# Softmax denominators applied to the value sums of a whole group, and a token transform cut by output place modulo four, in a two-block transformer kernel

## The chip, the cores and the metric

One Trainium2 chip, one core. The metric is the device time of one launch in microseconds, the median of the runs of a kernel. The core has five engines with a queue of instructions each (TensorE = PE, VectorE = DVE, ScalarE = ACT, GpSimd = POOL, SyncE = SP), which run beside each other and wait for each other by semaphores.

## The reference

Two blocks run one after the other on 512 tokens of width 1024, all float32. The change touches the first block only. It has two layers; in layer 0 the 512 tokens (x) and 256 context tokens (ctx) go through the mixers, in layer 1 the 512 x tokens alone. A layer projects its input and feeds four mixers of 256 channels, whose outputs are joined and multiplied by `w_out`:

```
s = jnp.einsum('bqhgd,bkhd->bhgqk', qg, k) * ATTN_SCALE        # 4 query heads over 2 key heads, 768 keys
p = jax.nn.softmax(s, axis=-1)
o = jnp.einsum('bhgqk,bkhd->bqhgd', p, v)
...
uf = u.reshape(b, n, N_FOURIER_HEADS, FOURIER_HEAD_DIM)        # fourier mixer, 4 heads of 64
y = jnp.fft.fft2(uf, axes=(1, 3), norm='ortho').real           # over tokens and over the 64 channels
four = y.reshape(b, n, W_FOURIER) @ w_f
...
conv = silu(layer_norm(depthwise_conv31(glu))) @ w_pw          # and a pooling mixer
mix = jnp.concatenate([attn, four, conv, pool], axis=-1) @ w_o
```

## The kernel before

Activations lie with channels on the 128 partitions and tokens along the free axis. Almost all time goes into large products by weights, which TensorE does as three products of high and low parts. Between the input product `win` and the output product `wout` of each layer of the first block stands the **mixers stage**, some 130 us in layer 0 (about 136 to 273 us of the profiled execution) and 110 us in layer 1 (about 951 to 1062 us).

Its skeleton is attention, cut into pairs: 128 queries of the two heads that share a key head. Layer 0 has ten: pairs 0 to 3 (x queries, first key head), pair 4 (all ctx queries), 5 to 8 and 9 (the same for the second key head). Layer 1 has eight, 0 to 3 and 4 to 7. A **group** is what fills one set of value sums in the bank `MM` (printed as misc): it ends with pairs 3, 4, 8 and 9 in layer 0 (`pair_ends`), with 3 and 7 in layer 1. Per pair `i`:

- PE `scores(i)` writes the scores into banks `S` (L1216). DVE `tops(i)` takes the row maxima (L2604) and multiplies them by -0.125 (L2606). ACT `exps(i)` writes the exponentials into `W` and their sums (L1820). DVE `norms(i)` inverts the sums (L2613) and multiplies the exponentials by them in place (L2616).
- In pieces of 256 keys (three for an x pair, two for each of ctx's): PE `turn_probs` transposes four 128x128 blocks into the bank `M1` (L1228), ACT copies `M1` to `probs_t` (L1838), PE `weigh` adds their products with the values to `MM` (L1240). There is one `M1`, so the next turn waits for the copy.
- After a group: ACT `end` copies `MM` to the high operand of `wout` (L1828), DVE `end` forms the low operand (L2185), and only then may the next pair's first `weigh` overwrite `MM`.

PE runs `scores(i+1)` ahead of the pieces of pair `i`. The other mixers are laid between the pieces by a hand-written table, `BETWEEN`, with a place (pair, "a") ahead of `scores(i+1)` and (pair, piece) behind a turn. Its steps: the last panel (12) of `win`; `ft`, the channel transform of one block of 128 tokens (two float32 products of 256 columns into one of two banks `F`, L1149, copied out by ACT, L1788); `dft`, the token transform (per block of 128 tokens four products of 512 columns for x, L1161, 16 in all; 8 of 256 columns for ctx), copied out by ACT (L1795); `mean`, `square`, `sum`, `spread`, the layer norm of the convolution; and the small products `wf`, `pool`, `pointwise`.

The queue order of every engine is fixed by the program. DVE per pair: `norms(i)`, `tops(i+1)`, `between(i,"a")`, `end(i-1)`, `beside(i)` (pooling, convolution taps L2677), `between(i,c)`, `behind(i)` (modulation work on weights, L2344, for later stages). ACT per pair: `between(i,"a")`, `end(i-1)`, the copies with `between(i,c)`, `exps(i+1)`. Ahead of `tops(0)` DVE ends the preparation of queries and keys (three rope products per panel, L2335 to L2337), low parts of weights (L2175) and convolution taps. POOL forms low parts of weights, here `wlo` of the first panels of `wout` (L855), and is idle otherwise.

## Time and profile before

| | us |
|---|---|
| median of three runs (2194.21 to 2199.99) | 2199.31 |
| the profiled execution | 2195.83 |
| its span, first to last instruction | 2193.9 |
| mean granted TensorE clock | 0.989 |

The span is 1.93 us shorter than the execution's own time, and stays so whatever happens inside. The rows below come from that execution, in microseconds from the span's start. A releaser behind an arrow is the instruction that ended the idle time in front of the bracket.

### The profile page before, as it was taken

How to read it: one execution, taken by the hardware profiler on the slowest of the kernel's cores; microseconds unless marked ns; L12 is line 12 of the kernel's file. 1: busy time of each engine (PE TensorE's matmuls, PEld its weight loads, DVE VectorE, ACT ScalarE, POOL GpSimd, SP SyncE). 2: the span in 40 equal slices, each digit the busy share in tenths (PEclk: the TensorE clock that was granted, in tenths of full speed). 3: DMA queues.
4: the chain of work that ended last, by engine and by line, in shares of the span. 5: the costliest groups of instructions: out<-in, count | busy, mean ns of one | idle time of the engine just before them, and what ended most of it. 6: DMA issues, size and time to landing. Idle time of an engine off the chain costs nothing.

```text
span 2193.9 us, 27688 instructions
## 1 busy us (share of the span) xinstructions
PE 2116.8 (96%) x10852; PEld 1748.0 (80%) x10852; DVE 1310.5 (60%) x1897; ACT 841.4 (38%) x1362; POOL 639.7 (29%) x330
## 2 busy tenths in 40 slices
PE   9998899999999999989999999999999999999898
PEld 6885688989899998865778888877788888788656
DVE  5988587777787778997765522265231444532272
ACT  5334426414244244535452222242372222334552
POOL 0000003332223233200444444454234444323402
PEclk9999999999999999999999999999999999989999
DMA  8312141242423324222434232335223333311401
GB/s 329 111 56 94 68 154 39 70 142 90 132 87 102 120 82 139 87 82 91 131 94 151 79 114 86 99 94 152 69 69 95 97 98 98 92 55 57 139 1 58
DMA packets 68656, 219.56 MB, mean 100 GB/s; under 512 B 8112, under 2 KB 14000, under 8 KB 67376
## 3 DMA queue, kind: packets, MB, share of 16 engines
q1 hardware_dynamic: 66080, 212.08, 30.4%
q10 hardware_dynamic: 2448, 5.72, 0.8%
q8 instruction: 86, 1.41, 0.3%
q14 instruction: 42, 0.34, 0.0%
HBM read 210.17 MB, written 2.10 MB: 97 GB/s over the span
## 4 chain that ended last, share of the span: by engine, by line
PE 81%; DVE 10%; ACT 4%; issue 3%; POOL 1%; DMA 0%; POOLq 0%; DVEq 0%; ACTq 0%
PE prod L879 54%; PE prod L950 7%; PE misc L950 5%; DVE conv_acc L2677 2%; PE prod L1080 1%; PE misc L969 1%; PE prod L1161 1%; PE prod L1216 1%; PE prod L1129 1%; PE misc L1394 1%; PE misc L1067 1%; PE prod L1044 1%; POOL wlo L855 1%; PE misc L1240 1%; DVE stat L2604 1%
## 5 line engine op out<-in xcount | busy, mean ns | idle before, releaser
L855 POOL TENSOR_TENSOR wlo<-ring,whi 128x1024 fp32r<-128x1024 f32 (+4 forms) x232 | 493.7, 2128 | 1243.6 <-ACT whi L1491 1243.4
L879 PE MATMUL prod<-operand_hi,whi 128*128 128x512 f32 (+1 forms) x1416 | 507.4, 379 | 6.0 <-POOL operand_lo L824 3.4
L879 PE MATMUL prod<-operand_hi,wlo 128*128 128x512 f32 (+1 forms) x1416 | 501.1, 375 | 0.0
L879 PE MATMUL prod<-operand_lo,whi 128*128 128x512 f32 (+1 forms) x1416 | 500.4, 374 | 0.0
L1491 ACT ACTIVATE whi<-ring 128x1024 fp32r<-128x1024 f32 (+4 forms) x259 | 245.2, 947 | 498.0 <-PE prod L879 470.0
L879 PEld LDWEIGHTS prod<-operand_hi,whi 128*128 128x128 f32 x1416 | 253.7, 188 | 62.9 <-POOL operand_lo L824 5.8
L879 PEld LDWEIGHTS prod<-operand_hi,wlo 128*128 128x128 f32 x1416 | 253.3, 188 | 48.4
L879 PEld LDWEIGHTS prod<-operand_lo,whi 128*128 128x128 f32 x1416 | 253.3, 188 | 46.9
L879 PE MATMUL prod<-hidden_hi,whi 128*128 128x512 f32 (+1 forms) x528 | 188.3, 357 | 2.3 <-DVE hidden_lo L2479 0.9
L879 PE MATMUL prod<-hidden_lo,whi 128*128 128x512 f32 (+1 forms) x528 | 187.9, 356 | 0.0
L879 PE MATMUL prod<-hidden_hi,wlo 128*128 128x512 f32 (+1 forms) x528 | 186.7, 354 | 0.0
L838 POOL TENSOR_TENSOR wlo<-ring,whi 128x512 fp32r<-128x512 f32 x60 | 87.7, 1463 | 226.1 <-ACT whi L1583 226.1
L2398 DVE SCALAR_TENSOR_TENSOR resid<-prod,par,resid 128x512 f32<-128x512 f32 x120 | 75.5, 657 | 106.5 <-PE prod L879 105.1
L2344 DVE CUSTOM_DVE_ANT_0 mod_junk<-modw,silu_c,par 128x1024 bf16<-128x1024 f32 x68 | 125.6, 1847 | 0.7
L879 PEld LDWEIGHTS prod<-hidden_hi,whi 128*128 128x128 f32 x528 | 99.5, 189 | 19.9 <-DVE hidden_lo L2836 2.3
L879 PEld LDWEIGHTS prod<-hidden_hi,wlo 128*128 128x128 f32 x528 | 99.2, 188 | 14.8
L879 PEld LDWEIGHTS prod<-hidden_lo,whi 128*128 128x128 f32 x528 | 99.5, 188 | 13.8
L2677 DVE SCALAR_TENSOR_TENSOR conv_acc<-glu,par,conv_acc 128x798 f32<-128x798 f32 (+1 forms) x120 | 107.0, 934 | 1.3
L2344 DVE CUSTOM_DVE_ANT_0 modw<-modw,silu_c,par 128x1024 f32<-128x1024 f32 x68 | 102.0, 1499 | 0.0
L1583 ACT ACTIVATE whi<-ring 128x512 fp32r<-128x512 f32 x100 | 62.7, 627 | 82.2 <-PE prod L879 31.5
L2833 DVE TENSOR_TENSOR ffn_h<-ffn_silu,prod 128x512 f32<-128x512 f32 (+1 forms) x23 | 16.3, 710 | 111.2 <-PE prod L879 111.2
L950 PE MATMUL prod<-operand_hi,whi 128*128 128x384 f32 x240 | 80.2, 334 | 0.0
(443 smaller groups left out, 3660.5 us busy)
## 6 DMA issues: line engine op xcount, KB each, us to landing
ring<-in_w SPq DMA_DIRECT2D x226, 512.0 KB, 3.6
modw<-in_wmod SPq DMA_DIRECT2D x68, 512.0 KB, 3.7
ring<-in_w SPq DMA_DIRECT2D x32, 384.0 KB, 4.0
ring<-in_w SPq DMA_DIRECT2D x32, 320.0 KB, 2.9
mod_pair<-in_wpair SPq DMA_DIRECT2D x8, 1024.0 KB, 16.5
ring<-in_wmod SPq DMA_DIRECT2D x12, 512.0 KB, 4.3
dft<-in_dftx SPq DMA_DIRECT2D x8, 512.0 KB, 5.1
resid<-in_xt SPq DMA_DIRECT2D x4, 768.0 KB, 7.2
```

The lines of the kernel that those rows point to most:

```text
L838: nc.gpsimd.tensor_tensor(weight_slot(wlo, q, i), ring[PLACE["panel", j + of] % RING][:, at_:at_ + 512], weight_slot(whi, q, i).bitcast(F3 ...
L855: nc.gpsimd.tensor_tensor(wlo_of(j)[:, 0:w], ring[PLACE["panel", j] % RING][:, 0:w], whi_of(j)[:, 0:w].bitcast(F32), ALU.subtract).then_in ...
L879: mm = pe.matmul(G[b][:, t0:t0 + tn], w[:, k * P:(k + 1) * P], a[:, t0:t0 + tn], start=(i == 0 and q == 0), stop=(i == g.kc - 1 and q == 2))
L950: mm = pe.matmul(bank, w[:, k * P:(k + 1) * P], x[:, k, :], start=(idx in (0, 1, 3, 5) and k == 0 and t == 0), stop=(k == 3 and t == 2), s ...
L969: mm = pe.matmul(out[:, h * tb:h * tb + h], square[:, t:t + P], sel, start=(c == 0 and tb == 0), stop=(c == nchunks - 1 and tb == nb - 1), ...
L1044: pe.matmul(unit_bank(i, a)[:, 0:nk], QN[:, 2 * hp + a, P * qb:P * qb + P], KN[:, 2 * hp + a, 0:nk], start=True, stop=False)
L1067: mm = pe.matmul((M1, MM)[a][:, kb * P:NX], VO[:, kb, (2 * hp + a) * P:(2 * hp + a + 1) * P], dprobsT[a][:, PT_AT[kb]:PT_AT[kb] + NX - P * ...
L1491: nc.scalar.activation(whi_of(j)[:, 0:w], ring[PLACE["panel", j] % RING][:, 0:w], ACT.Copy).then_inc(hi_ready, 1)
L1583: nc.scalar.activation(weight_slot(whi, q, i), src, ACT.Copy).then_inc(w_hi, 1)
L2344: nc.vector.tensor_tensor_reduce((junk, w)[s][:, 0:DC * P], w[:, 0:DC * P], silu_c[:, 1024 * s:1024 * (s + 1)], 1.0, col, ALU.mult, ALU.ad ...
L2398: ins = nc.vector.scalar_tensor_tensor(X[:, p, t0:t0 + tn], G[b][:, t0:t0 + tn], pa(f"mod{l}")[:, col:col + 1], X[:, p, t0:t0 + tn], ALU.m ...
L2677: ins = nc.vector.scalar_tensor_tensor(o, glu[:, c, tap:tap + wide], w, o, ALU.mult, ALU.add)
```

## The change

**Softmax.** The exponentials are no longer multiplied by the inverse sums; `norms` is gone, and the first turn of a pair waits for the exponentials alone. The factor 0.125 goes into the query gain once, so the maxima come out negated from the reduction itself. `MM` gathers unscaled sums. When a group ends, DVE inverts its row sums (`invert_sums`, 128x8 or 128x4), ACT spreads each over 64 columns (`spread_inverse`, ahead of the pair's last copy), PE transposes that into `M1` (`turn_inverse`, 4 blocks for x and 2 for ctx, behind the last copy and ahead of the last `weigh`), ACT copies `M1` out (`copy_share`, behind `exps(i+1)`), DVE multiplies `MM` by it (`scale_weighed`, behind the next pair's `tops`), and ACT's `end` and DVE's `end` read the product. The next pair's first turn waits for `copy_share`, its first `weigh` for `scale_weighed`.

**Token transform.** Tokens that lie 256 and 128 apart are added and subtracted ahead of the channel transform: six POOL instructions in layer 0 (two of 128x2x256, four of 128x2x128) and four in layer 1 (two of each), in `fold_blocks`. Output places that leave the same remainder modulo four (two for ctx) then need only one block of 128 tokens. `ft` takes two products more each for blocks 2 and 3; `dft` has 16 products of 128 columns for x and 8 for ctx. In `BETWEEN` they stand at (2,"a") and (2,1) for x, eight at each, and at (3,"a") and (3,1) for ctx, four at each; the entries at (2,0), (3,0) and (4,"a"), and in layer 1 all of pair 3, are gone. The tables of the token transform shrink from six loads (four in layer 1) to two (one), and `smallw` grows from 768 KB to 1 MB per layer.

```
@@ BETWEEN, layer 0 (layer 1 the same at pair 2, and nothing but mean at pair 3)
-    (2, "a"): [("dft", 0, 0, 0), ("dft", 0, 0, 1)], (2, 0): [("dft", 0, 0, 2)], (2, 1): [("dft", 0, 0, 3)],
-    (3, "a"): [("dft", 0, 1, 0), ("dft", 0, 1, 1)], (3, 0): [("dft", 0, 1, 2)], (3, 1): [("dft", 0, 1, 3)],
-    (4, "a"): [("dft", 1, 0, 4), ("dft", 1, 0, 5), ("dft", 1, 1, 4), ("dft", 1, 1, 5)], (4, 1): [("mean", 0)],
+    (2, "a"): [("dft", 0, 0)], (2, 1): [("dft", 0, 1)],
+    (3, "a"): [("dft", 1, 0)], (3, 1): [("dft", 1, 1)],
+    (4, 1): [("mean", 0)],
@@ POOL, called ahead of the first panel of wout{l}
+            def fold_blocks(l):
+                u, done, q = PR[:, 0:2, :], FOLDS * l, 2 * P
+                pool.wait_ge(bank_free[BANK[GEMM[f"win{l}"].j0 + 9]], RANK[GEMM[f"win{l}"].j0 + 9])
+                pool.wait_ge(bank_free[BANK[GEMM[f"win{l}"].j0 + 10]], RANK[GEMM[f"win{l}"].j0 + 10])
+                fold(folds[:, :, 0:q], u[:, :, 0:q], u[:, :, q:2 * q], ALU.add)
+                fold(u[:, :, q:2 * q], u[:, :, 0:q], u[:, :, q:2 * q], ALU.subtract)
+                pool.wait_ge(folded, done + 2)
+                fold(u[:, :, 0:P], folds[:, :, 0:P], folds[:, :, P:q], ALU.add)
+                fold(u[:, :, P:q], folds[:, :, 0:P], folds[:, :, P:q], ALU.subtract)
+                if l == 0:
+                    fold(folds[:, :, q:q + P], u[:, :, NX:NX + P], u[:, :, NX + P:NT], ALU.add)
+                    fold(u[:, :, NX + P:NT], u[:, :, NX:NX + P], u[:, :, NX + P:NT], ALU.subtract)
@@ PE between: ft
+                            pe.wait_ge(folded, FOLDS * l + (4 if tb < 4 else 6))
...
+                                if tb in (2, 3):
+                                    pe.matmul(o, PR[:, a, 2 * P:3 * P], dftd, start=True, stop=False)
+                                    mm = pe.matmul(o, PR[:, a, 3 * P:4 * P], turned_by[TURN_OF[tb]], start=False, stop=True)
@@ PE between: dft
+                            for i in range((4, 2)[s]):
+                                tb, r = (4 + i, i) if s else (i, TURN_OF[i])
+                                for q in range(2):
+                                    mm = pe.matmul(F[:, 512 * a + r * P:512 * a + r * P + P],
+                                                   ftok[:, tb * 512 + a * 256 + q * P:tb * 512 + a * 256 + (q + 1) * P],
+                                                   dft[s][:, (2 * r + q) * P:(2 * r + q + 1) * P], start=(q == 0), stop=(q == 1))
@@ PE turn_probs, weigh, mixers
-                        pe.wait_ge(pair_probs, before + i + 1)
+                        pe.wait_ge(pair_exp, 2 * (before + i) + 2)
+                    if c == 0 and i - 1 in ends:
+                        pe.wait_ge(share_copied, ended(i - 1))
...
-                        pe.wait_ge(operand_lo, ops + order["end", i - 1] + 1)
+                        pe.wait_ge(weighed_scaled, ended(i - 1))
...
+                def turn_inverse(i):
+                    pe.wait_ge(inverse_spread, ended(i))
+                    pe.wait_ge(pair_copied, chunk_base(l, i + 1))
+                    for b in range(ends[i][2] // P):
+                        mm = pe.transpose(M1[:, b * P:(b + 1) * P], shares[ended(i) % 2][:, b * P:(b + 1) * P], ident)
+                    mm.then_inc(inverse_turned, 1)
@@ ACT mixers
                 def end(i):
                     if i in ends:
                         h, q0, qn = ends[i]
-                        act.wait_ge(pair_weighed, chunk_base(l, i + 1))
-                        nc.scalar.activation(XH[:, h // 2, q0:q0 + qn], MM[:, 0:qn], ACT.Copy).then_inc(operand, 1)
+                        act.wait_ge(weighed_scaled, ended(i))
+                        nc.scalar.activation(XH[:, h // 2, q0:q0 + qn], shares[ended(i) % 2][:, 0:qn], ACT.Copy).then_inc(operand, 1)
@@ DVE mixers
+                        nc.vector.tensor_reduce(stat[:, 8 + u:8 + u + nq], S[:, 1024 * a:1024 * a + nq * nk].rearrange("p (b t) -> p b t", b=nq),
+                                                AX.X, ALU.max, negate=True).then_inc(pair_negmax, 1)
...
                 for i in range(len(pairs)):
-                    norms(i)
+                    invert_sums(i)
                     if i + 1 < len(pairs):
                         tops(i + 1)
                     between(i, "a")
+                    scale_weighed(i - 1)
                     end(i - 1)
```

The first piece is POOL's queue at the start of the program's `wout0` work, before and then after. `wlo` with ring and whi are low parts of a weight panel, proj is `PR` and work_82 the spare tile `folds`.

```order
L855 TENSOR_TENSOR wlo_58<-ring_52,whi_56 128x1024 [waits hi_ready]
L855 TENSOR_TENSOR wlo_59<-ring_53,whi_57 128x1024 [waits hi_ready]
L855 TENSOR_TENSOR wlo_59<-ring_54,whi_57 128x1024 [waits hi_ready,lo_ready]
L855 TENSOR_TENSOR wlo_58<-ring_55,whi_56 128x1024 [waits hi_ready]
L855 TENSOR_TENSOR wlo_59<-ring_53,whi_57 128x1024 [waits hi_ready,lo_ready]
```

```order
L894 TENSOR_TENSOR wlo_58<-ring_52,whi_56 128x1024 [waits hi_ready]
L894 TENSOR_TENSOR wlo_59<-ring_53,whi_57 128x1024 [waits hi_ready]
L862 TENSOR_TENSOR work_82<-proj 128x2x256 [waits bank_free1,bank_free0]
L862 TENSOR_TENSOR proj<-proj 128x2x256
L862 TENSOR_TENSOR proj<-work_82 128x2x128 [waits folded]
L862 TENSOR_TENSOR proj<-work_82 128x2x128
L862 TENSOR_TENSOR work_82<-proj 128x2x128
L862 TENSOR_TENSOR proj<-proj 128x2x128
L894 TENSOR_TENSOR wlo_59<-ring_54,whi_57 128x1024 [waits hi_ready,lo_ready]
L894 TENSOR_TENSOR wlo_58<-ring_55,whi_56 128x1024 [waits hi_ready]
```

The six foldings stand ahead of the two low parts of layer 0's `wout` (ring_54 and ring_55).

The second piece is ACT's queue in layer 0 from the exponentials of pair 4 to those of pair 5, before and then after. probs_t is the copy of turned probabilities, operand_hi the high operand of `wout`, misc is `M1` or `MM`.

```order
L1820 ACTIVATE work_76,stat<-prod,stat 128x256 [waits pair_negmax]
L1820 ACTIVATE work_76,stat<-prod,stat 128x256
L1795 ACTIVATE proj<-prod 128x256 [waits dft_used] x2
L1828 ACTIVATE operand_hi<-misc 128x512 [waits pair_weighed]
L1838 ACTIVATE probs_t_83<-misc 128x512 [waits pair_weighed,pair_turned]
L1838 ACTIVATE probs_t_84<-misc 128x512 [waits pair_weighed,pair_turned]
L1820 ACTIVATE work_77,stat<-prod,stat 128x768 [waits pair_negmax,pair_turned]
```

```order
L1884 ACTIVATE work_76,sums<-prod,stat 128x256 [waits pair_negmax]
L1884 ACTIVATE work_76,sums<-prod,stat 128x256
L1905 ACTIVATE shares_128<-misc 128x512 [waits inverse_turned]
L1893 ACTIVATE operand_hi<-shares_128 128x512 [waits weighed_scaled]
L1918 ACTIVATE probs_t_83<-misc 128x512 [waits pair_weighed,pair_turned]
L1899 ACTIVATE shares_127<-inverse 128x256 [waits inverse_ready]
L1918 ACTIVATE probs_t_84<-misc 128x512 [waits pair_weighed,pair_turned]
L1884 ACTIVATE work_77,sums<-prod,stat 128x768 [waits pair_negmax,pair_turned]
```

The copy to operand_hi stays ahead of the first copy of pair 4, and what it waits for is DVE's product where it was PE's last sum of pair 3.

The third piece is DVE's queue around the end of the same group (pair 3), after; before, the same stretch has the two reductions each followed by a scaling, the products of `norms(4)` ahead of them, and the low operand reading misc.

```order
L2695 RECIPROCAL inverse<-sums 128x8 [waits pair_exp]
L2685 TENSOR_REDUCE stat<-prod 128x2 [waits pair_scores]
L2685 TENSOR_REDUCE stat<-prod 128x2
L2767 SCALAR_TENSOR_TENSOR conv_acc<-glu,par,conv_acc 128x798 [waits conv_tick] x8
L2695 RECIPROCAL inverse<-sums 128x4 [waits pair_exp]
L2685 TENSOR_REDUCE stat<-prod 128x1 [waits pair_scores]
L2685 TENSOR_REDUCE stat<-prod 128x1
L2702 TENSOR_TENSOR shares_128<-misc,shares_128 128x512 [waits pair_weighed,share_copied]
L2266 TENSOR_TENSOR operand_lo<-shares_128,operand_hi 128x512 [waits operand,weighed_scaled]
```

The product that scales the group (L2702) stands behind eight convolution taps and both reductions of pair 5.

## Rows read from the trace of the kernel before

**Rows 1.** The page: shares of the chain that ended last.

```profile
PE 81%; DVE 10%; ACT 4%; issue 3%; POOL 1%; DMA 0%; POOLq 0%; DVEq 0%; ACTq 0%
```

**Rows 2.** Chain of waits, layer 1's entry: start us, us, engine, tile, line.

```profile
964.17 2.95 DVE conv_acc L2677
...
967.93 0.75 DVE conv_acc L2677
```

**Rows 3.** Timeline, DVE, layer 0's entry: start, us, instruction xcount, idle before in brackets.

```profile
138.02 1.23 DVE L2175 TENSOR_TENSOR wlo<-ring,whi 128x1024 fp32r<-128x1024 f32 x1
...
141.22 5.01 DVE L2677 SCALAR_TENSOR_TENSOR conv_acc<-glu,par,conv_acc 128x798 f32<-128x798 f32 x5
146.78 0.96 DVE L2604 TENSOR_REDUCE stat<-prod 128x1 f32<-128x768 f32 x1 [0.56 <-PE prod L1216]
```

**Rows 4.** Timeline, ACT, layer 0: the copy-out that frees the foldings' input.

```profile
136.16 0.81 ACT L1882 ACTIVATE proj<-prod 128x768 f32<-128x768 f32 x1 [7.38 <-PE prod L879]
```

**Rows 5.** Timelines, POOL, both entries.

```profile
147.25 2.40 POOL L855 TENSOR_TENSOR wlo<-ring,whi 128x1024 fp32r<-128x1024 f32 x1 [116.76 <-ACT whi L1491]
...
964.16 2.40 POOL L855 TENSOR_TENSOR wlo<-ring,whi 128x1024 fp32r<-128x1024 f32 x1 [56.39 <-ACT whi L1491]
```

**Rows 6.** Groups by form, POOL: busy us, mean ns, idle before.

```profile
L824 POOL TENSOR_TENSOR operand_lo<-work,operand_hi 128x512 fp32r<-128x512 f32 x8 | 10.4, 1296 | 28.9 <-ACT work L1552 23.2 <-ACT operand_hi L1549 5.7
...
L855 POOL TENSOR_TENSOR wlo<-ring,whi 128x256 fp32r<-128x256 f32 x8 | 6.7, 841 | 9.9 <-ACT whi L1491 9.8
```

**Rows 7.** Timeline, DVE, layer 1's entry.

```profile
953.40 1.01 DVE L2734 SCALAR_TENSOR_TENSOR proj<-proj,par,prod 128x768 f32<-128x768 f32 x1
...
968.60 0.95 DVE L2604 TENSOR_REDUCE stat<-prod 128x1 f32<-128x768 f32 x1
```

**Rows 8.** Timelines, PE, both entries.

```profile
145.18 1.56 PE L1216 MATMUL prod<-proj 64*128 64x512 f32 x8
...
152.06 1.13 PE L1216 MATMUL prod<-proj 64*128 64x512 f32 x4
...
971.87 2.93 PE L1216 MATMUL prod<-proj 64*128 64x512 f32 x8 [3.90 <-ACT work L1820]
```

**Rows 9.** A stretch: us, busy us of five engines, granted clock, DMA share, GB/s.

```profile
972.00:975.00 3.00, 3.00 (x9) 1.32 (x10) 0.79 (x3) 0.00 (x0) 0.00 (x0) 0.50 0.00 0
```

**Rows 10.** Timelines, PE: a half of the x token transform, and 128-column float32 products.

```profile
172.80 3.70 PE L1161 MATMUL prod<-dft,fourier_tok 128*128 128x512 f32 x8
...
2076.50 0.60 PE L1044 MATMUL prod<-k_nope,q_nope 128*128 128x128 f32 x4
2077.04 0.49 PE L1049 MATMUL prod<-k_rope,resid 64*128 64x128 f32 x4
```

**Rows 11.** Groups by form, PE, 136 to 273 us: the token transform's two forms.

```profile
L1161 PE MATMUL prod<-dft,fourier_tok 128*128 128x512 f32 x32 | 15.1, 605 | 0.0
...
L1161 PE MATMUL prod<-dft,fourier_tok 128*128 128x256 f32 x16 | 3.7, 386 | 0.0
```

**Rows 12.** Chain of waits, layer 0, end of the first group.

```profile
178.04 0.97 DVE stat L2604
...
204.75 0.69 DVE operand_lo L2185
...
205.58 0.66 PE misc L1240 x8
```

**Rows 13.** Timeline, DVE, the same stretch.

```profile
188.70 0.16 DVE L2613 RECIPROCAL stat<-stat 128x1 f32<-128x1 f32 x1
...
190.16 0.68 DVE L2604 TENSOR_REDUCE stat<-prod 128x2 f32<-128x512 f32 x1
190.87 0.17 DVE L2606 TENSOR_SCALAR stat<-stat 128x2 f32<-128x2 f32 x1
...
202.63 0.96 DVE L2604 TENSOR_REDUCE stat<-prod 128x1 f32<-128x768 f32 x1 [0.80 <-PE prod L1216]
```

**Rows 14.** Timeline, ACT, the same stretch.

```profile
201.41 0.59 ACT L1828 ACTIVATE operand_hi<-misc 128x512 fp32r<-128x512 f32 x1
```

More of the change, by code:

```diff
@@ L281, in chunk_base, with sum_column @@
     return (28 if l else 0) + sum(len(pieces(pair)) for pair in pairs1(l)[:i])
+def sum_column(l, i, qb, a):
+    return 8 * sum(e < i for e in pair_ends(l)) + 2 * (pairs1(l)[i][1] % NX // P + qb) + a
 def pair_ends(l):
@@ L302 @@
     (1, "a"): [("ft", 0), ("ft", 1)], (1, 0): [("ft", 2)], (1, 1): [("ft", 3)],
-    (2, "a"): [("dft", 0, 0, 0), ("dft", 0, 0, 1)], (2, 0): [("dft", 0, 0, 2)], (2, 1): [("dft", 0, 0, 3)],
-    (3, "a"): [("dft", 0, 1, 0), ("dft", 0, 1, 1)], (3, 0): [("dft", 0, 1, 2)], (3, 1): [("dft", 0, 1, 3)], (3, 2): [("mean", 0)],
+    (2, "a"): [("dft", 0, 0)], (2, 1): [("dft", 0, 1)],
+    (3, 2): [("mean", 0)],
     (4, "a"): [("square",), ("wf", 0, 1)], (4, 0): [("sum", 0)],
@@ L340, in mix_ops @@
     return len(mix_order(l))
+FOLDS = 6
+TURN_OF = (0, 2, 1, 3)
 SQUARE_AT = (1, 4, 5, 6, 7, 0, 2, 3)
@@ L843, in _ @@
                     j, w = g.j0 + p, g.kc * P
+                    if g.name[:4] == "wout" and p == 0:
+                        fold_blocks(int(g.name[4]))
                     if p == (4 if g.name in ("fin10", "eqk") else 2) and g.name in SPLIT_LOW:
@@ L1115, in mixers, with ended @@
                 ops, before, nb, fb = OPS[f"mix{l}"], 10 * l, width // P, 6 * l
+                def ended(i):
+                    return 4 * l + sorted(ends).index(i) + 1
                 reader = [(bank_free[0], RANK[g.j0 + 12])] * 2
@@ L1268, in mixers @@
                         between(i, c)
+                    if i in ends:
+                        turn_inverse(i)
                     weigh(i, c)
@@ L1777, in mixers, with ended @@
                 pairs, ends, nb, fb, before = pairs1(l), pair_ends(l), width // P, 6 * l, 10 * l
+                def ended(i):
+                    return 4 * l + sorted(ends).index(i) + 1
                 wide = ACC_W if l == 0 else NX
@@ L1789, in between @@
                                                  ACT.Copy).then_inc(ft_copied, 1)
-                        elif kind == "dft" and step[3] in (3, 5):
-                            _, s, a, _ = step
+                        elif kind == "dft":
+                            _, s, a = step
                             t0, tn = segs[s]
@@ L1835, in mixers @@
                         at = chunk_base(l, i) + c
+                        if c == len(pieces(pairs[i])) - 1:
+                            spread_inverse(i)
                         act.wait_ge(pair_turned, at + 1)
@@ L1841, in mixers @@
                         exps(i + 1)
+                    copy_share(i)
                 end(len(pairs) - 1)
@@ L2638, in _ @@
             dve.wait_ge(par_landed, 16)
+            for l in range(2):
+                nc.vector.tensor_scalar(pa(f"qg{l}"), pa(f"qg{l}"), 0.125, None, ALU.mult).then_inc(q_scaled, 1)
             for c in range(1, DC):
@@ L3097, in dft_tables @@
     for nn in (NX, NC):
-        a = 2 * np.pi * (np.outer(np.arange(nn), np.arange(nn)) % nn) / nn
+        r = nn // P
+        a = 2 * np.pi * (np.outer(np.arange(P), np.arange(nn)) % nn) / nn
         s = 1.0 / np.sqrt(nn * 64.0)
-        t = np.stack([np.cos(a) * s, np.sin(a) * s], axis=1)
-        out.append(t.reshape(nn // P, P, 2 * nn).astype(np.float32))
+        t = np.stack([np.cos(a) * s, np.sin(a) * s], axis=1).reshape(P, 2, P, r)
+        out.append(t.transpose(0, 3, 1, 2).reshape(P, 2 * nn).astype(np.float32))
     a = 2 * np.pi * (np.outer(np.arange(64), np.arange(64)) % 64) / 64
-    d = np.zeros((2, 64, 2, 2, 64))
-    for b in range(2):
-        d[b, :, 0, b] = np.cos(a)
-        d[b, :, 1, b] = -np.sin(a)
-    return out[0], out[1], d.reshape(P, 256).astype(np.float32)
+    cos, sin = np.cos(a), np.sin(a)
+    d = np.zeros((3, 2, 64, 2, 2, 64))
+    for i, (first, second) in enumerate(((cos, -sin), (-sin, -cos), (sin, cos))):
+        for b in range(2):
+            d[i, b, :, 0, b] = first
+            d[i, b, :, 1, b] = second
+    return out[0], out[1], d.reshape(3, P, 256).transpose(1, 0, 2).reshape(P, 768).astype(np.float32)
 def rope_tables():
```

109 lines of the change are left out of this document (65 added, 44 removed).

## The prediction

> **What bounds the kernel now.** I read the page's chain first. It lies on PE for four fifths of the span [rows 1], but that is an average: most of it are the large weight products, which the change does not touch. What the change is worth is decided inside two stages of 137 and 111 us, so I read the chain and the timelines there. Three places matter; the reader should look at each for the engine that is waited for.
>
> At the entry of layer 1 DVE has no gap. Its convolution taps run up to the first reduction at 968.60 [rows 2, 7], and PE, out of work, waits 3.90 for the exponentials that follow [rows 8]. In layer 0 the entry has a little slack: DVE waits 0.56 for the scores, and PE still has its panel until `scores(1)` at 152.06 [rows 3, 8].
>
> At the first group end of layer 0 the chain is on DVE when it starts (178.04) and when it ends (204.75), and PE's first value product of pair 4 then starts at 205.58, released by DVE's low operand [rows 12]. Between these, PE's own fillers fit almost exactly into DVE's work: DVE waits only 0.80 for `scores(5)` [rows 13]. So PE and DVE are about equally long there, and a cut of one alone is paid only up to the other.
>
> **The foldings at the entry of layer 0.** Their input is free at 136.97 [rows 4]. No row has this instruction; the nearest are POOL's 128x512 two-input subtraction at 1.30 and its 128x256 one at 0.84 [rows 6]. I take these: two of the first size and four of the second are 2 x 1.30 + 4 x 0.84 = 5.96. The low part of `wout` that now stands behind them takes 2.40 [rows 5]. Before, POOL stood idle up to it. Now 8.36 us of POOL work lie beside DVE's low part, rope products and taps from 138.02 on, all of which read two tiles in SBUF [rows 3]. What that does is shown by one pair of rows: POOL's 2.40 at 964.16 [rows 5] begins with a DVE tap at 964.17, and this tap takes 2.95 where the next but one takes 0.75 [rows 2]. It lost 2.20 of 2.40, or 0.92 of POOL's time. By that the taps end 8.36 x 0.92 = 7.7 later; 0.56 is covered by the old wait, so `tops(0)` starts 7.1 later, at 153.9. From there to `scores(1)` layer 1 needs 971.87 - 968.60 = 3.27 [rows 7, 8], less two scalings of 0.17 [rows 13] that fall away. So `scores(1)` starts at about 156.8 instead of 152.06: **+4.8** (bounds: 0 if nothing collides, +5.5 if all 8.36 are lost).
>
> The Trainium skill, "SBUF — State Buffer", section "Who interferes with whom", speaks against this placing: a DVE instruction with two SBUF inputs and a GpSimd instruction that reads SBUF share one port pair, it is an exclusive lock, and the loser "fully blocks". The trace agrees up to 0.20 of 2.40 us. By the rule the loss would be the whole 8.36 and the term +5.5; the sum below goes by the row.
>
> PE then stands still for almost 5 us. In layer 1, behind 3.90 of idle time, the granted clock is 0.50, the lower level of 1.2 GHz [rows 9], and `scores(1)` takes 2.93 instead of 1.56 [rows 8]. The same here: **+1.5** with a little for the next turn (bounds 0 to 3).
>
> **Token transform, layer 0.** A 256-column product is 3.7 / 8 = 0.46 [rows 11]; four more in `ft`: **+1.9**. A 128-column one: four records take 2077.04 - 2076.50 = 0.54, so a product of two records 0.27 [rows 10]. Eight of them replace 3.70 ahead of `scores(3)` [rows 10]: 2.2 - 3.7 = **-1.5**. The rest of the gain, which is most, falls between `scores(3)` and the first group end: 11.1 of x and 3.7 of ctx products less 8 + 8 of 0.27, or 10.5 of PE work. It meets the DVE chain.
>
> **First group end.** From `tops(3)` to the low operand DVE takes 204.75 - 178.04 = 26.71 [rows 12]. Off this go `norms(3)` and `norms(4)`, 1.46 each, from 188.70 to 190.16 [rows 13], six scalings of 0.17, and the 0.80 of waiting, since PE is now early; two reciprocals of 0.16 come in. That is 2.92 + 1.02 + 0.80 - 0.32 = 4.4, and scaling `MM` can start 22.3 after `tops(3)`. Taken alone that would be -4.4. But ACT's copy to the high operand now waits for this product, and it stands in ACT's queue ahead of the first copy of pair 4's pieces. That copy has to free `M1` before PE can turn the second piece, and behind that turn stands the value product. Behind the 0.69 of the scaling (the low operand of [rows 12] as its price) so come 0.59 [rows 14], a copy of the same shape and 0.59, and a turn of some 0.6, with 0.1 of latency: 22.3 + 2.6 = 24.9 against 205.58 - 178.04 = 27.5 [rows 12]. **-2.6**. PE loses 10.5 of work and gains 4, so about 6 become idle time at the second turn of pair 4, and the products behind it (value product, `mean`) start at the lower clock: **+1.5** by the same row (0 to 3).
>
> **Rest of layer 0.** At the second group end the same order costs the two copies, 1.2, less what the shorter `tops` return: **+1.0**, and **+0.5** of clock, bounds 0 to 1.5. `norms(7)` and the scalings ahead of later turns: **-0.8** (half of 1.46, since ACT's copies are next late). Groups 8 and 9 end where nothing hides it: one spread of 0.59, four turns of 0.13 and two more: **+1.3**. Table loads and the copies out of `F` cost nothing: they land or run while PE is in other pieces; without that cover a copy would be 0.6.
>
> Sum of layer 0: 4.8 + 1.5 + 1.9 - 1.5 - 2.6 + 1.5 + 1.0 + 0.5 - 0.8 + 1.3 = **+7.6**.
>
> **Layer 1.** Foldings of 2 x 1.30 + 2 x 0.84 = 4.28, starting as DVE enters 952. One of them can pass beside the instruction at 953.40, which reads a PSUM bank [rows 7] (1.0); of the rest 0.92 is lost, and two scalings fall away: 3.0 - 0.3 = **+2.7** (bounds +0.6 to +4). The low part at 964.16 collided already and is no new cost; the clock there is low already. `ft` **+1.9**, first half of `dft` **-1.5**. The second half then stands at one place where there were two of 1.85; the turn that lost its filler waits 0.8 for its copy: **-0.7**. At pair 3 7.4 of filler go; `scores(4)` then waits for the exponentials, and turns for copies, so I count 5.4 of it: **-5.4**. The group end gives back **+2.0**, by ACT's order as above but with no taps ahead of the scaling; a further wait for clock **+0.5** (0 to 2). The last end has the transposes, 0.5, and 0.3 of its chain in the open, less 0.4 of scalings: **+0.4**. Sum 2.7 + 1.9 - 1.5 - 0.7 - 5.4 + 2.0 + 0.5 + 0.4 = **-0.1**.
>
> **Rivals.** *The foldings do not collide*, because they fall into DVE's issue gaps or run faster than their neighbours. For it: DVE's wait of 0.56 and the PSUM-reading instruction; against it, the tap at 964.17. Then +4.8 and +1.5 go in layer 0 and 3.0 in layer 1: 7.5 - 9.3 = -1.8, 2197.5 us.
>
> *The handovers cost more*: at each of the six group ends ACT and PE stop behind DVE's product and PE restarts at the lower clock. It decides where PE's idle time ahead of the restart is like the 3.90 of [rows 8]. At 1.5 each that is 9, of which 2.5 are counted: +14, 2213 us. For it: the fillers that separated these waits are gone. Against: four of the ends have DVE work that is short.
>
> *PE is the bound throughout*, as the page's 81% has it. Then all removed PE work counts: in layer 0 15.1 + 3.7 [rows 11], less 24 x 0.27 = 6.5, plus 1.9 of `ft` and 12 turned blocks of 0.135, 1.6: -8.8; in layer 1 -15.1 + 4.3 + 1.9 + 1.1 = -7.8. Together -16.6, **2182.7 us**, on the other side. It decides if DVE's path to a group end shrinks by as much as PE's; by the rows it shrinks by 4.4 of 10.5. It would also need the foldings to be free.
>
> **How the numbers follow.** The sum is +7.6 - 0.1 = +7.5: the profile after would be 2195.83 + 7.5 = 2203.3. That execution lies 3.5 below the median of the runs shown, so against the median it is 2199.31 + 7.5 = 2206.8, rounded 2207. A measurement of this kernel tells some 0.3%, 6.6 us, from no change, so the edges are 2192.7 and 2205.9. Chances: the forecast 0.53, with 2201 to 2212 by its bounds; no collision 0.22 (2195 to 2201); dearer handovers 0.12 (2212 to 2216); PE-bound 0.13 (2180 to 2194). Range 2195 to 2214, which leaves out the PE-bound case and some of the dear one. Slower by over 0.3%: 0.12 and two thirds of the forecast, 0.46; faster 0.12; within, 0.42. The forecast's middle lies just beyond the edge.
>
> **What would show it.** Right: DVE taps at 138 to 150 us of two to three times their length beside POOL rows, `tops(0)` of layer 0 at about 154, `scores(1)` at 157 with a granted clock near 0.5; an idle PE of 5 to 7 us ahead of the second turn of pair 4, released by ACT. Wrong: normal taps beside the foldings; foldings far from 1.3 and 0.84; a first `weigh` of pair 4 that comes without idle time; scores after the idle time at 1.5.

## The result and the profile after

The changed kernel takes 2202.61 us (median of 13 runs, 2198.97 to 2206.85), the kernel before 2199.21 (13 runs, 2194.21 to 2201.20). The ratio is 1.0020, with a 95% interval of 1.0011 to 1.0029: slower, by 2.4 to 6.4 us, and within the 0.3% that the prediction named. The forecast of 2207 had the sign and overrated the size: +7.5 was forecast, +3.4 lies between the medians.

Below "wout" of a layer is taken at its second panel, the first PE work behind the last value product. "Layer 0" is the time from `scores(0)` to that panel, 132.8 us in the changed kernel (145.92 to 278.71) and 125.2 before (145.18 to 270.40); "layer 1" the same, 92.6 (970.67 to 1063.27) and 95.2 (962.78 to 1058.00). What happens ahead of `scores(0)` is in neither. In layer 1 a part of the change lies there: the foldings start at 957.97, PE's last small products ahead of `scores(0)` wait 4.19 for DVE, where they waited 3.15 before, and `scores(0)` comes 2.0 later.

```profile
961.38 1.54 PE L1073 MATMUL prod<-con,work 128*128 128x128 f32 x6 [4.19 <-DVE proj L2825]
```

So for layer 1 I also count from the small products one step earlier (950.86, before 945.01), ahead of the foldings: 112.4 in the changed kernel, 113.0 before.

The page of the changed kernel: busy time, and the shares of the chain. The shares hardly move [rows 1]. PE is busy for 7.7 us less (2116.8 before); that is busy time at whatever clock, so stretches at a lower clock hide a part of the products that are gone.

```profile
PE 2109.1 (96%) x10888; PEld 1753.2 (80%) x10888; DVE 1287.9 (59%) x1799; ACT 847.0 (38%) x1374; POOL 654.5 (30%) x340
...
PE 79%; DVE 10%; ACT 5%; issue 3%; POOL 1%; DMA 1%; SPq 0%; POOLq 0%; DVEq 0%; ACTq 0%
```

The entry of layer 0, timelines of DVE and POOL (start, us, instruction, count), to be laid beside [rows 3, 5]:

```profile
138.77 2.10 DVE L2256 TENSOR_TENSOR wlo<-ring,whi 128x1024 fp32r<-128x1024 f32 x1
140.80 1.77 DVE L2416 TENSOR_TENSOR work<-work,sinT 128x512 f32<-128x512 f32 x1
...
143.75 1.11 DVE L2418 TENSOR_TENSOR proj<-proj,work 128x512 f32<-128x512 f32 x1
144.79 8.11 DVE L2767 SCALAR_TENSOR_TENSOR conv_acc<-glu,par,conv_acc 128x798 f32<-128x798 f32 x5
152.81 1.82 DVE L2685 TENSOR_REDUCE stat<-prod 128x1 f32<-128x768 f32 x2
```

```profile
137.87 1.93 POOL L862 TENSOR_TENSOR work<-proj 128x512 f32<-128x512 f32 x1 [107.26 <-ACT proj L1963]
139.75 2.27 POOL L862 TENSOR_TENSOR proj<-proj 128x512 f32<-128x512 f32 x1
...
147.99 2.97 POOL L894 TENSOR_TENSOR wlo<-ring,whi 128x1024 fp32r<-128x1024 f32 x1 [1.10 <-ACT whi L1549]
```

Five taps take 8.11 instead of 5.01, the low part 2.10 instead of 1.23, the three rope products behind it 1.77, 1.11 and 1.11 where each takes 0.69 before. From `scores(0)` to `tops(0)` it is now 152.81 - 145.92 = 6.89, before 1.60: DVE is 5.3 later. POOL is held up too: its first two foldings take 1.93 and 2.27, where e1 below has 1.29 for each.

The first group end of layer 0, timelines of PE, DVE and ACT. [rows 12 to 14] answer to them; `mean` is the product of conv_acc with con, `sum` the small products of con with glu, `wf` the product at 215.00. First PE before, then the changed kernel.

```profile
203.86 0.66 PE L1228 MATMUL misc<-con,work 128*128 128x128 f32 x4 [0.69 <-ACT probs_t L1838]
...
206.16 2.95 PE L1174 MATMUL prod<-conv_acc,con 128*128 128x512 f32 x8
...
219.67 4.18 PE L969 MATMUL prod<-con,glu 128*128 128x1 f32 x24
```

```profile
155.72 1.56 PE L1262 MATMUL prod<-proj 64*128 64x512 f32 x8 [2.84 <-ACT work L1884]
...
178.25 2.05 PE L1209 MATMUL prod<-dft_x,fourier_tok 128*128 128x128 f32 x16
...
205.69 1.11 PE L1276 MATMUL misc<-con,work 128*128 128x128 f32 x4 [6.27 <-ACT probs_t L1918]
206.74 1.12 PE L1288 MATMUL misc<-probs_t,vtok 128*64 128x128 f32 x8
207.79 5.15 PE L1220 MATMUL prod<-conv_acc,con 128*128 128x512 f32 x8
...
223.37 1.11 PE L1276 MATMUL misc<-con,work 128*128 128x128 f32 x4 [3.46 <-ACT probs_t L1918]
...
225.46 5.28 PE L1008 MATMUL prod<-con,glu 128*128 128x1 f32 x24
```

```profile
181.91 1.82 DVE L2685 TENSOR_REDUCE stat<-prod 128x1 f32<-128x768 f32 x2 [3.72 <-PE prod L1262]
...
203.81 0.68 DVE L2702 TENSOR_TENSOR shares<-misc,shares 128x512 f32<-128x512 f32 x1
```

```profile
204.52 0.63 ACT L1893 ACTIVATE operand_hi<-shares 128x512 fp32r<-128x512 f32 x1 [6.81 <-DVE shares L2702]
205.06 0.58 ACT L1918 ACTIVATE probs_t<-misc 128x512 f32<-128x512 f32 x1
```

Read them from DVE to PE. The scaling ends at 204.5. ACT has stood 6.81 for it, copies the product to the high operand and only then makes the copy that was held up behind it. PE has stood 6.27 for that copy (0.69 before) and turns the second piece in 1.11 instead of 0.66; `mean` behind it takes 5.15 instead of 2.95. The stretch view (us, busy us of PE, PEld, DVE, ACT and POOL, granted clock, DMA) shows the clock at its lower level of 1.2 GHz through it:

```profile
205.00:208.00 3.00, 2.31 (x13) 1.65 (x14) 2.75 (x4) 2.10 (x5) 0.00 (x0) 0.50 0.00 0
208.00:212.00 4.00, 4.00 (x6) 1.98 (x7) 0.36 (x2) 1.20 (x4) 0.00 (x0) 0.50 0.43 131
```

In layer 1 the group end is the same in small: PE waits 2.00 at the second turn of pair 4 and, from a third turn on, runs at the lower clock.

```profile
979.26 1.99 PE L1262 MATMUL prod<-proj 64*128 64x512 f32 x8 [3.39 <-ACT work L1884]
...
1027.00 0.66 PE L1276 MATMUL misc<-con,work 128*128 128x128 f32 x4 [2.00 <-ACT probs_t L1918]
...
1029.06 1.12 PE L1276 MATMUL misc<-con,work 128*128 128x128 f32 x4 [0.75 <-ACT probs_t L1918]
```

### The profile page after: what moved, and what is told of

Read it like the earlier page. It is cut to its first block, busy times and chain, and to the rows that moved or that the text cites. A ratio compares the mean times of both kernels' runs of the same rounds, so it can differ in the third digit from the quotient of the medians.

```text
span 2200.9 us, 27706 instructions
## 1 busy us (share of the span) xinstructions
PE 2109.1 (96%) x10888; PEld 1753.2 (80%) x10888; DVE 1287.9 (59%) x1799; ACT 847.0 (38%) x1374; POOL 654.5 (30%) x340
## 4 chain that ended last, share of the span: by engine, by line
PE 79%; DVE 10%; ACT 5%; issue 3%; POOL 1%; DMA 1%; SPq 0%; POOLq 0%; DVEq 0%; ACTq 0%
PE prod L918 53%; PE prod L989 7%; PE misc L989 5%; DVE conv_acc L2767 3%; PE prod L1119 1%; PE misc L1008 1%; PE prod L1171 1%; PE misc L1276 1%; PE prod L1262 1%; PE misc L1452 1%; PE misc L1106 1%; PE misc L1288 1%; POOL wlo L894 1%; PE prod L1083 1%; ACT whi L1549 1%
## 5 line engine op out<-in xcount | busy, mean ns | idle before, releaser
L989 PE MATMUL prod<-operand_hi,wlo 128*128 128x384 f32 x240 | 80.3, 334 | 0.0
```

Source lines behind the costliest of these rows:

```text
L989: mm = pe.matmul(bank, w[:, k * P:(k + 1) * P], x[:, k, :], start=(idx in (0, 1, 3, 5) and k == 0 and t == 0), stop=(k == 3 and t == 2), s ...
```

## The experiments

Each ratio is against runs of the kernel before on the same chip at the same time (their median lay between 2197.4 and 2199.2), with its 95% interval. The last two columns are the stage lengths defined above, from each kernel's profile; a second number is from a second profile. e2, e5, e6 and e9 rest on 5, 6, 4 and 6 runs, the others on 10 to 13. The layer 1 column counts from `scores(0)` and so leaves out by how much this itself comes later: 2.0 in the changed kernel, e3, e4 and e8, 0.8 in e10.

| kernel | median, us | ratio | layer 0 | layer 1 |
|---|---|---|---|---|
| before | 2199.2 | 1 | 125.2, 126.4 | 95.2, 95.2 |
| changed | 2202.6 | 1.0020 (1.0011 to 1.0029) | 132.8, 133.4 | 92.6, 90.0 |
| e1 foldings behind the low part | 2200.3 | 1.0014 (1.0006 to 1.0023) | 129.9 | 94.8 |
| e2 softmax part alone | 2208.8 | 1.0049 (1.0037 to 1.0061) | 133.0 | 98.7 |
| e3 transform part alone | 2199.1 | 1.0006 (0.9998 to 1.0015) | 129.6 | 90.9 |
| e4 ACT's copy behind | 2194.8 | 0.9998 (0.9987 to 1.0009) | 126.1 | 89.4 |
| e5 = e1 and e4 | 2192.7 | 0.9971 (0.9959 to 0.9982) | 123.2 | 91.3 |
| e6 = e5 and taps moved | 2176.8 | 0.9899 (0.9884 to 0.9914) | 117.8 | 84.5 |
| e7 = e2 and ACT's copy behind | 2196.6 | 0.9990 (0.9980 to 0.9999) | 125.8 | 94.1 |
| e8 changed, PE kept busy | 2202.8 | 1.0018 (1.0009 to 1.0027) | 131.5 | 93.6 |
| e9 before, taps moved | 2206.7 | 1.0037 (1.0024 to 1.0049) | 135.2 | 96.4 |
| e10 = e6 without the softmax part | 2196.6 | 0.9991 (0.9981 to 1.0000) | 128.6 | 93.1 |

**e1: foldings behind the low part of wout's first panel.**

```
-                    if g.name[:4] == "wout" and p == 0:
-                        fold_blocks(int(g.name[4]))
...
                     nc.gpsimd.tensor_tensor(wlo_of(j)[:, 0:w], ...).then_inc(lo_ready, 1)
+                    if g.name[:4] == "wout" and p == 0:
+                        fold_blocks(int(g.name[4]))
```

> The changed kernel with one thing moved: POOL's foldings stand behind the low part of wout's first panel instead of ahead of it, so they run while DVE reduces scores out of PSUM or waits. Port theory (DVE's entry work loses most of POOL's time): in layer 0 the taps ahead of tops(0) go back to about 5.0 us for five (8.1 in the changed kernel), tops(0) starts about 5 us earlier, scores(1) about 3 us earlier; in layer 1 between 0 and 1.5 us come back, since the low part collides there already and some foldings then meet the last taps. Sum -3 to -4.5: 2198.1 to 2199.6 us against the changed kernel's 2202.6. Rival (the entry is set by the chain of semaphores, or by the order of POOL's queue, and the longer taps are only a sign): no change, 2202 to 2203.

Timelines of DVE and POOL in layer 0:

```profile
141.54 5.01 DVE L2767 SCALAR_TENSOR_TENSOR conv_acc<-glu,par,conv_acc 128x798 f32<-128x798 f32 x5
146.96 1.82 DVE L2685 TENSOR_REDUCE stat<-prod 128x1 f32<-128x768 f32 x2 [0.41 <-PE prod L1262]
```

```profile
149.78 1.29 POOL L862 TENSOR_TENSOR work<-proj 128x512 f32<-128x512 f32 x1
...
153.77 0.72 POOL L862 TENSOR_TENSOR work<-proj 128x256 f32<-128x256 f32 x1
```

The five taps are back at 5.01, `tops(0)` starts 1.61 behind `scores(0)` as before, and layer 0 is 2.9 shorter. A folding without a neighbour takes 1.29 or 0.72; the row for the small ones (0.84) was too high. In layer 1 the foldings now meet the last taps, five of which take 7.70 against 6.09 in the kernel before; counted from ahead of the foldings layer 1 is 112.5, as long as the changed kernel's 112.4.

The ratio falls by 0.0006, 1.3 us, less than expected, and the two intervals overlap; that the foldings lengthen DVE's work rests on the durations, not on this ratio.

**e2 and e3: the two parts apart.** The diff is the change's own, one part of it each.

> The kernel before with the softmax part alone (unscaled value sums, one scaling per group); the token transform and its fillers are those of before, nothing is folded. Forecast's theory (the softmax part frees DVE, PE keeps its fillers, so it has no idle time that lowers the clock): at the first group end of layer 0 -1 to -2, later ends +1.3, shorter tops and no norms -1, layer 1 about -1; sum -2 (0 to -4), 2195 to 2199 us against 2199.2. Rival (the handover at the group ends is dear by itself, since ACT and PE stop behind DVE's product whatever PE has to do): +2 to +5, 2201 to 2204.

> The kernel before with the token transform's part alone (foldings on POOL, short products, new places of the fillers); softmax as before, with norms. Forecast's theory (entries +2.9 and +1.5 by the port; ft +1.9 a layer; the 10.5 us of PE work that go meet a DVE chain that stays as long, so PE waits 7 to 9 us ahead of the first value product of pair 4 and restarts at the lower clock): layer 0 +3 to +6, layer 1 -2 to 0; sum +2 to +5, 2201 to 2204 us. Rival (PE is the bound, the removed products count in full where nothing else changes): -12, 2187 us.

The softmax part alone, PE at the first and second group end of layer 0:

```profile
207.00 0.66 PE L1244 MATMUL misc<-con,work 128*128 128x128 f32 x4 [3.08 <-ACT probs_t L1884]
...
208.18 4.63 PE L1188 MATMUL prod<-conv_acc,con 128*128 128x512 f32 x8
...
223.24 1.12 PE L1244 MATMUL misc<-con,work 128*128 128x128 f32 x4 [3.47 <-ACT probs_t L1884]
```

My theory fell here: with all its fillers PE still stands 3.1 and 3.5 ahead of the second turns, and `mean` takes 4.63 instead of 2.95; and the softmax part costs +10.8 us by itself, more than the rival said. The transform part alone, PE at the same place:

```profile
193.59 0.66 PE L1260 MATMUL misc<-con,work 128*128 128x128 f32 x4 [3.73 <-DVE work L2650]
...
209.03 4.11 PE L1206 MATMUL prod<-conv_acc,con 128*128 128x512 f32 x8
```

It gives +1.3, with an interval that includes no change, and is far from the -12 of a kernel bound by PE: where products are gone PE waits for `norms` (3.73), and `mean` takes 4.11. The two parts together are +4.4 where their sum would be +12. By these rows both leave PE waiting and at the lower clock at the same group end, and in the changed kernel it waits there once; that this is the whole difference was not tried apart.

**e4: ACT's copy of the group behind the next pair's second copy.**

```
-                    end(i - 1)
                     for c in range(len(pieces(pairs[i]))):
...
                         nc.scalar.activation(probs_t[at % 3][:, :], M1[:, :], ACT.Copy).then_inc(pair_copied, 1)
+                        if c == 1:
+                            end(i - 1)
```

> The changed kernel with one thing moved: ACT's copy of a scaled group to the high operand stands behind the next pair's second copy of turned probabilities instead of ahead of its first. Queue theory (that copy, waiting for DVE's product, holds up M1): the second turns of pairs 4 and 5 in layer 0 and of pair 4 in layer 1 come at once (0.7 of waiting instead of 6.3, 3.5 and 2.0), the value products behind them 1.2 us earlier each; sum -2.5 to -4, 2198.5 to 2200 us. Rival (the value product waits for the scaling anyway and what is late is the scaling and the clock): -0.5 to -1.5, 2201 to 2202.

PE at the same group ends:

```profile
199.20 0.66 PE L1276 MATMUL misc<-con,work 128*128 128x128 f32 x4 [0.69 <-ACT probs_t L1917]
203.73 1.12 PE L1288 MATMUL misc<-probs_t,vtok 128*64 128x128 f32 x8 [3.87 <-DVE shares L2703]
204.78 4.72 PE L1220 MATMUL prod<-conv_acc,con 128*128 128x512 f32 x8
...
219.09 0.66 PE L1288 MATMUL misc<-probs_t,vtok 128*64 128x128 f32 x8 [1.28 <-DVE shares L2703]
```

The second turn comes at once, the wait is now for the scaling itself, and at the second group end 1.28 is left of 3.46. The ratio falls by 0.0022, 4.8 us, more than expected. Layer 0 is 6.7 shorter: 2.1 up to `mean`, 2.8 from there to `sum`, 1.8 from `sum` to `scores(7)`, and nothing behind that. By my estimate two pairs of copies of some 1.2 are 2.4 of it and the rest is PE at the upper instead of the lower clock (the second turns 0.66 for 1.11, `sum` 3.15 for 5.28).

**e7: the same move in the softmax part alone.**

> The softmax part alone, with ACT's copy of a scaled group behind the next pair's second copy. Queue theory (what the softmax part costs by itself, +10.8, is ACT's copy holding up M1 and the clock that falls in that wait): most of it goes, ratio 0.999 to 1.001, 2195 to 2199.5 us. Rival (the cost is the added chain itself: spread, transposes, copy, scaling): only the two copies go, ratio 1.003 to 1.004, 2204 to 2206.

```profile
205.58 0.66 PE L1256 MATMUL misc<-probs_t,vtok 128*64 128x128 f32 x8 [0.68 <-ACT probs_t L1883]
206.17 2.95 PE L1188 MATMUL prod<-conv_acc,con 128*128 128x512 f32 x8
```

The whole +10.8 goes, and 0.1% beyond. So what the softmax part costs is where one copy per group end stands in ACT's queue, with the waits and the lower clock that follow from it. All the rest of the part, the spread, transposes and scaling that come in and the `norms` that go, is together no loss.

**e8: PE kept busy ahead of the second turn of pair 4.** Six products that nobody reads fill the wait; `mean` overwrites their result.

```
                         between(i, c)
+                        if l == 0 and (i, c) == (4, 0):
+                            claim(0, 1)
+                            for _ in range(6):
+                                pe.matmul(F[:, 0:512], dftd[:, 0:P], smallw[:, 0:512], start=True, stop=True)
```

> The changed kernel with six float32 products of 512 columns that nobody reads (5.6 us of PE work) between the first and second turn of pair 4 in layer 0, where PE stands still for 6.27. Clock theory (PE's idle time there puts it on the lower clock, and that lies on the path): the second turn, the value product and mean run at the upper clock (0.66, 0.66 and 2.95 instead of 1.11, 1.12 and 5.15), wf comes 3 us earlier, 2199 to 2200 us. Rival (the path there is DVE's, the slow products cost nothing): no change, 2202; or the filler delays the turn: +0.5 to +2.

```profile
200.58 5.32 PE L1328 MATMUL prod<-smallw 128*128 128x512 f32 x12
207.02 0.65 PE L1276 MATMUL misc<-con,work 128*128 128x128 f32 x4 [1.12 <-ACT probs_t L1922]
207.61 0.66 PE L1288 MATMUL misc<-probs_t,vtok 128*64 128x128 f32 x8
208.20 2.95 PE L1220 MATMUL prod<-conv_acc,con 128*128 128x512 f32 x8
```

At the place the clock theory holds: turn, value product and `mean` take 0.65, 0.66 and 2.95 for 1.11, 1.12 and 5.15. From `scores(3)` to `wf` it is 213.22 - 181.56 = 31.66, in the changed kernel 215.00 - 180.23 = 34.77, so 3.1 of layer 0 was the lower clock there, and it stays won to the end of the layer. The time doesn't show it: 1.0018 beside the 1.0020 of the changed kernel, 2202.8 us where 2199 to 2200 were expected. In this profile, of the slowest of the ten executions, a stretch at the lower clock lies behind `scores(1)` (2.49 long) that the changed kernel's first profile doesn't have, and layer 1 is 1.0 longer. Whether the 3.1 shows in the whole time this run does not decide.

**e5 and e6: both moves, and taps moved into DVE's waits.** The changed kernel's DVE waits 9.14 ahead of `tops(2)` of layer 0.

```
-                    conv_taps(((25, 30, 35, 40, 45, 50), (25, 35, 45, 53, 57, 62))[l][p - 5])
+                    conv_taps(((25, 30, 35, 40, 45, 50), (25, 35, 45, 53, 57, 57))[l][p - 5])
...
-                    if l == 0 and i < 5:
-                        conv_taps((52, 52, 54, 62, 62)[i])
+                    if i < 5:
+                        conv_taps(((60, 60, 62, 62, 62), (62, 62, 62, 62, 62))[l][i])
```

> Both moves at once on the changed kernel: foldings behind the first low part of wout, ACT's copy of a scaled group behind the next pair's second copy. If the two costs are independent (one at the entries, one at the group ends), the changes of ratio add: 1.0020 - 0.0006 - 0.0022 = 0.9992, some 2195.6 us beside 2197.4 of the kernel before. If an earlier entry is eaten up by the wait at the first group end, the entry's part vanishes: 0.9998.

> As e5, and convolution taps of DVE moved into its idle time: in layer 0 eight taps from beside pair 3 to beside pair 0, in layer 1 the last five taps from ahead of tops(0) to beside pair 0. If the group end of layer 0 is bound by DVE (eight taps of 1.05 stand between tops(4) and the scaling), scaling comes some 8 us earlier, PE's idle time of 6 ahead of pair 4's products goes, and with it the low clock: -6 to -9 in layer 0; in layer 1 scores(1) comes 3 to 4 us earlier. Sum -9 to -13 against e5, 2183 to 2187 us. If PE or ACT is the bound at these places: 0 to -3.

e6, DVE and PE in layer 0:

```profile
158.25 12.79 DVE L2768 SCALAR_TENSOR_TENSOR conv_acc<-glu,par,conv_acc 128x798 f32<-128x798 f32 x10
...
197.17 0.68 DVE L2703 TENSOR_TENSOR shares<-misc,shares 128x512 f32<-128x512 f32 x1
```

```profile
169.40 0.66 PE L1276 MATMUL misc<-con,work 128*128 128x128 f32 x4
...
198.00 0.66 PE L1288 MATMUL misc<-probs_t,vtok 128*64 128x128 f32 x8 [0.68 <-ACT probs_t L1917]
198.58 2.95 PE L1220 MATMUL prod<-conv_acc,con 128*128 128x512 f32 x8
```

e5 is a little better than the sum of e1 and e4 (0.9971 for 0.9992), by about as much as the intervals together allow. e6 is the version that beats both kernels: -1.0%, 2176.8 us. The scaling no longer has eight taps ahead of it. With ACT's copy moved alone (e4) PE still waited 3.87 for the scaling; now it waits 0.68, for the copy of the piece itself, and `mean` takes 2.95 again. The two edits of taps, one in each layer, were not tried apart. It gains 0.72% on e5, 15.8 us, more than the 9 to 13 expected.

**e9 and e10: are these the taps alone?** e9 is the kernel before with only that edit; e10 is e6 with the softmax part undone.

> The kernel before with nothing but e6's move of convolution taps (eight from pair 3 to pair 0 in layer 0, five from ahead of tops(0) to pair 0 in layer 1). If e6's gain is the taps' alone, the same 0.7% comes here: 2184 us. If it needs the room that the change makes on DVE (9 us of waiting ahead of tops(2) where the kernel before has 5.4 with norms in between) and the PE work that it removes: layer 0 +1 to +3, since norms(1) comes later and PE's fillers are as long as DVE's work, layer 1 -3 to -5; sum -4 to 0, 2195 to 2199 us.

> The transform part alone (softmax with norms as before), with the foldings behind the low part and e6's taps; e6 without the softmax part. If the softmax part earns its chain once ACT's copy stands behind: this is slower than e6 by 0.2 to 0.5%, ratio 0.992 to 0.995. If its gain is used up by the four more handovers: same as e6, 0.990.

e9, DVE and PE in layer 0:

```profile
157.44 12.80 DVE L2677 SCALAR_TENSOR_TENSOR conv_acc<-glu,par,conv_acc 128x798 f32<-128x798 f32 x10
```

```profile
171.75 1.12 PE L1228 MATMUL misc<-con,work 128*128 128x128 f32 x4 [5.25 <-DVE work L2616]
```

Neither expectation held for e9: it is slower by 0.37%. Ten taps stand ahead of `norms(1)`, and the first turn of pair 1 waits 5.25 for it and then takes 1.12 instead of 0.66; layer 1, for which -3 to -5 was expected, has a wait of 4.31 at the same turn and is 1.2 longer. With the softmax part that turn waits for ACT alone, and in e6 it follows `scores(2)` without a wait (169.40, 0.66 long). e10 says the same from the other side: without the softmax part e6 loses 0.92%, more than the 0.2 to 0.5 expected. On the kernel before, the taps' move is a loss; the large gain comes only with the softmax part, and the softmax part by itself is no loss only once ACT's copy is out of the way (e2, e7).

**e11 and e12: second profiles of both kernels.**

> The kernel before once more, for a second profile. If its first profile (2195.8, 3.4 under the median of its runs) was a lucky one by where the clock fell, this one has stretches at the lower clock at other places outside the mixers stages, or more of them, each worth about 1.7 us, and the same times inside these stages within 0.5 us. If the stages themselves vary, they differ by more.

> The changed kernel once more, for a second profile: inside the two mixers stages the same as in its first within 0.5 us (layer 0 132.8 from scores(0) to the second panel of wout, layer 1 92.6), outside them stretches at the lower clock that come and go.

The second profiled execution of before took 2197.91, of the changed kernel 2202.33. Inside the stages not everything was the same within 0.5: layer 0 of before is 1.2 longer, layer 1 of the changed kernel 2.6 shorter. The clearest case is `scores(1)` of the changed kernel, with the same wait of 2.84 ahead of it in both profiles:

```profile
154.67 2.93 PE L1262 MATMUL prod<-proj 64*128 64x512 f32 x8 [2.84 <-ACT work L1884]
```

2.93 here, 1.56 in the first profile (155.72, above). The second profile was taken on chip 12; which chip gave the first is not on record. But the second is not the lower in clock throughout: in it `scores(1)` of layer 1, behind a wait of 3.34, takes 1.56, where the first has 1.99 behind 3.39 (979.26, above).

```profile
981.33 1.56 PE L1262 MATMUL prod<-proj 64*128 64x512 f32 x8 [3.34 <-ACT work L1884]
```

The stretch views around `scores(1)` of layer 0, in the second profile and in the first:

```profile
154.00:158.00 4.00, 3.33 (x10) 1.65 (x11) 0.35 (x1) 0.62 (x2) 0.00 (x0) 0.50 0.00 0
```

```profile
155.00:158.00 3.00, 2.28 (x14) 1.44 (x15) 0.67 (x1) 0.76 (x3) 0.00 (x0) 1.00 0.00 0
```

## Why the prediction was right, and where it was off

**Where the time goes.** The mechanisms of layer 0 were right in the main; that their sum is right to a tenth was luck. The sum was +7.6; the stage is 132.8 - 125.2 = 7.6 longer in the first pair of profiles and 7.0 in the second. Counted from `scores(0)`, the changed kernel is 3.1 later at `scores(3)` (forecast 6.7), 0.9 later at `mean` (4.1) and 7.6 later at the end. So the way to `scores(3)` was priced 3.6 too high, and what lies behind `mean` 3.2 too low: 6.7 for 3.5.

**The collision at the entry: mechanism right, size too large.** `tops(0)` came 5.3 later, not 7.1, and `scores(1)` 2.9 (9.80 behind `scores(0)` instead of 6.88), not 4.8. The term that failed is the share of POOL's time that DVE loses. I took 0.92 from one pair of rows in which POOL began first. Here low part, rope products and taps lost some 5.9 of the 7.9 that POOL's work takes by itself (2 x 1.29, 4 x 0.72, 2.40), 0.75; the 7.9 in place of my 8.36 is the smaller part of the miss. The starts look like turns of whole instructions: beside foldings of 1.29 the low part lost 0.87 and the first rope product 1.08, beside foldings of 0.72 the next two lost 0.42 each. Each loss is 0.2 to 0.4 less than the folding takes by itself; in the row of 0.92 it was 0.20 of 2.40, which weighs less. That the taps are normal without POOL beside them (e1) shows the collision. By the Trainium skill's rule of the exclusive lock ("SBUF — State Buffer", "Who interferes with whom"), as I read it, DVE would have lost the whole 7.9. This trace agrees with it in kind and not in the amount; the words "fully blocks" stand there with DVE's two-port modes, while of two SBUF inputs it says that they contend.

**The clock at the entry.** +1.5 was neither right nor wrong: absent in the first profile, there in the second (2.93 for 1.56), where it made `scores(3)` 2.8 later.

**Token transform.** Right: 16 records of 128 columns take 2.05, I had 2.16; from `scores(1)` to `scores(3)` it is 0.1 longer, forecast +0.4.

**The first group end.** Right, and to a tenth: from `tops(3)` to the first value product of pair 4 it is 206.74 - 181.91 = 24.8, predicted 24.9; PE's wait is 6.27, predicted about 6. The tenth is chance: the scaling starts 21.9 behind `tops(3)` (22.3), and what follows takes 2.9 (2.6), a slow turn among it. The order of ACT's queue was the step on which this hung, and e4 and e7 show it. The clock behind it was set at half its size: +1.5 for 3.1 (e8), since not the turn alone but also `mean`, 5.15 for 2.95, runs through the stretch.

**Second group end and the rest.** From `mean` to `sum` the changed kernel takes 4.2 longer (225.46 - 207.79 = 17.7, before 13.5), of which 2.2 is the slow `mean`. The other 2.0, and 1.9 more from `sum` to `scores(7)`, stand against the 1.5 predicted: the granted clock is 0.50 from 224 to 231, where the kernel before has 0.73. Behind that the forecast holds: -0.7 to `scores(9)` (-0.8) and +1.3 at the last two ends (+1.3). These losses and the small entry offset each other in the sum.

**Layer 1.** The predicted -0.1 was too high. Counted from ahead of the foldings to the second panel it is 112.4 - 113.0 = -0.6 in the first pair of profiles and 109.8 - 112.9 = -3.2 in the second. The entry cost 1.5 up to `scores(1)` instead of 2.7. From `scores(3)` to `mean` 5.6 went, near the forecast. From `sum` to `scores(6)` 4.2 and 2.9 were lost, more than the 2.5 predicted for the group end.

**The basis.** The sum was set on the median (2199.3 + 7.5), as if the profiles' difference were the medians'. Between the first profiles the difference is 2202.7 - 2195.83 = 6.9, close to the +7.5 of the sum, between the second 4.4, between the medians of 13 runs 3.4. (The first spans differ by 7.0: the time outside the span is 1.8 in the changed kernel, not 1.93.) So of the 4.4 us by which the forecast is too high, 3.5 are the step from one profile to the median: the first profile of before lies 3.4 below the median of its kernel, that of the changed kernel at its own. The time goes with the clock: of the changed kernel's 13 the one of 2198.97 has a mean granted clock of 0.986, the one of 2206.85 has 0.982. Which stretches the median execution loses can't be seen from two profiles; that stays open.

**The rivals.** No collision: false, by the taps' 8.11 and by e1. PE the bound: false, by e3 (+1.3 for -12). Dear handovers: the mechanism is true, and e2 and e7 show that it is the softmax part's price; as a forecast of the time (2213) it was wrong. What I missed most is this: I summed the two parts as if they were one list, and did not ask what each does alone. The softmax part is +0.49%, the transform +0.06% (no clear change), both together +0.20%; why not their sum is not shown.

## What to carry to other kernels

When an operation is moved from before a buffer's hand-over to behind it, look at each in-order queue for what now stands behind the new wait: here one ACT copy of 0.6 us, ahead of the copies that free a bank, cost 0.6% in the softmax part alone (e2 and e7), and moving it by two copies gave all of it back. Work that is taken off an engine need not give time until other work of that engine is moved into the room: here thirteen taps moved into DVE's waits were worth 0.7% (e6), and the same move without that room was a loss of 0.4% (e9). Set a predicted difference on the spread of executions, not on one profile: here the same wait was followed by either clock.
